# Placing the eighth slot of the weights' rings 32 bytes further on

## What was changed

Each of the three rings becomes a flat stretch of 64 bytes more than before. Slots 0 to 6 lie where they lay in it; slot 7 begins 8 float32, 32 bytes, further on. The two permanent rings (`raw` and `w_hi`; `w_lo` lies over `raw`) each push what is allocated behind them on by 64 bytes, so that address modulo 64 stays for all other tiles. No instruction is added or removed, and all counts, sizes and waits are the same.

```diff
+LEAD = 8
+LED_SLOT = 7
...
+RING = SLOTS * UNIT * P + 2 * LEAD
+
+
+class Ring:
+
+
+    def __init__(self, flat):
+        self.flat = flat
+
+    def unit(self, slot):
+        at = slot * UNIT * P + (LEAD if slot >= LED_SLOT else 0)
+        return self.flat[:, at : at + UNIT * P]
+
+    def chunk(self, slot, k):
+        return self.unit(slot)[:, k * P : k * P + P]
...
-        self.w_lo = self.over("w_lo", 0, [P, SLOTS, UNIT, P], F32R)
-        self.raw = sb("raw", [P, SLOTS, UNIT * P])
-        self.w_hi = sb("w_hi", [P, SLOTS, UNIT, P], F32R)
+        self.w_lo = Ring(self.over("w_lo", 0, [P, RING], F32R))
+        self.raw = Ring(sb("raw", [P, RING]))
+        self.w_hi = Ring(sb("w_hi", [P, RING], F32R))
...
-        p.w_hi[:, slot].rearrange("p k m -> p (k m)"), p.raw[:, slot], ACT.Copy
+        p.w_hi.unit(slot), p.raw.unit(slot), ACT.Copy
...
-        p.w_lo[:, slot].rearrange("p k m -> p (k m)"), p.raw[:, slot],
-        p.w_hi[:, slot].rearrange("p k m -> p (k m)").bitcast(F32), ALU.subtract,
+        p.w_lo.unit(slot), p.raw.unit(slot),
+        p.w_hi.unit(slot).bitcast(F32), ALU.subtract,
...
-        sp.dma_start(p.raw[:, c], w[g * SLOTS + c]).then_inc(p.sem[f"raw_full_{c}"], 16)
+        sp.dma_start(p.raw.unit(c), w[g * SLOTS + c]).then_inc(p.sem[f"raw_full_{c}"], 16)
...
-    mm(out, p.w_hi[:, slot, k], hi, start=start, stop=False, skip_group_check=skip)
-    mm(out, p.w_lo[:, slot, k], hi, start=False, stop=False, skip_group_check=skip)
-    return mm(out, p.w_hi[:, slot, k], lo, start=False, stop=stop, skip_group_check=skip)
+    mm(out, p.w_hi.chunk(slot, k), hi, start=start, stop=False, skip_group_check=skip)
+    mm(out, p.w_lo.chunk(slot, k), hi, start=False, stop=False, skip_group_check=skip)
+    return mm(out, p.w_hi.chunk(slot, k), lo, start=False, stop=stop, skip_group_check=skip)
```

More of the change, by code:

```diff
@@ L623, in first_pair @@
             start = k == 0 and not (b and one_bank)
-            mm(out, p.w_hi[:, slot, k], p.h_hi[:, k], start=start, stop=False, skip_group_check=True)
-            mm(out, p.w_lo[:, slot, k], p.h_hi[:, k], start=False, stop=False, skip_group_check=True)
+            mm(out, p.w_hi.chunk(slot, k), p.h_hi[:, k], start=start, stop=False, skip_group_check=True)
+            mm(out, p.w_lo.chunk(slot, k), p.h_hi[:, k], start=False, stop=False, skip_group_check=True)
     for b, out in enumerate(halves):
@@ L629, in first_pair @@
                 pe.wait_ge(p.sem["h_ready"], a("h_ready") - KD + k + 1)
-            ins = mm(out, p.w_hi[:, (u0 + b) % SLOTS, k], p.h_lo[:, k], start=False, stop=k == UNIT - 1,
+            ins = mm(out, p.w_hi.chunk((u0 + b) % SLOTS, k), p.h_lo[:, k], start=False, stop=k == UNIT - 1,
                      skip_group_check=True)
@@ L2059, in up_tensor @@
                     pe.wait_ge(p.sem["up_out"], a("up_out") + N_UP)
-                w_hi, w_lo = (w[:, s, 4 * b : 4 * b + 4].rearrange("p k m -> p (k m)") for w in (p.w_hi, p.w_lo))
+                w_hi, w_lo = (w.unit(s)[:, 4 * b * P : 4 * b * P + 4 * P] for w in (p.w_hi, p.w_lo))
                 mm(out, hi, w_hi, start=k == 0, stop=False)
```

## What the kernel has to compute

```python
def modulate(x, gain, shift, scale):
    return rms_norm(x, gain) * (1.0 + scale[:, None]) + shift[:, None]

def swiglu(h, w1, w3, w2):
    return (jax.nn.silu(h @ w1) * (h @ w3)) @ w2

    for l in range(DEPTH):
        mod = cond @ ada_w[l] + ada_b[l]
        sh1, sc1, g1, sh2, sc2, g2, sh3, sc3, g3 = jnp.split(mod, N_MOD, axis=-1)
        h = modulate(x, norm_ffn1[l], sh1, sc1)
        x = x + 0.5 * (1.0 + g1)[:, None] * swiglu(h, ffn1_w1[l], ffn1_w3[l], ffn1_w2[l])
        ...
```

## Where the time went without the edit

| what | before |
|---|---|
| median of 3 runs | 2904.61 us (2884.21 to 2907.83) |
| profiled execution | 2903.26 us |
| span of its one core | 2901.5 us |
| TensorE matmul busy | 2777.6 us (96%), 24636 instructions |
| VectorE busy | 2288.7 us (79%) |
| ScalarE busy | 1499.5 us (52%) |
| mean granted TensorE clock | 0.984 of full speed |
| read from HBM | 628.10 MB, 217 GB/s over the span |
| chain that ended last, by engine | TensorE 82%, VectorE 9%, ScalarE 5%, DMA 1% |

### Its profile

The page is one execution under the profiler, slowest core; times in us unless marked ns, Lnnn a source line. Parts: engine busy times, 40 slices in busy tenths (PEclk is TensorE's granted clock), DMA queues, the critical chain, the costliest instruction groups (busy, mean ns, idle before and its releaser), DMA issues.

```text
span 2901.5 us, 62065 instructions
## 1 busy us (share of the span) xinstructions
PE 2777.6 (96%) x24636; PEld 2694.8 (93%) x24636; DVE 2288.7 (79%) x3726; ACT 1499.5 (52%) x2555; POOL 450.0 (16%) x487
## 2 busy tenths in 40 slices
PE   5999989999999998999999999999999999999998
PEld 5999878999999998789999998899987999999998
DVE  7998766679978786666898988888877889777654
ACT  3435655564454475554545446544776644544642
POOL 0015012010110210200104011202046101102102
PEclk9999999999999999999999999999999999999999
DMA  8996403459968652135797884488421589676353
GB/s 337 350 360 207 153 17 117 137 181 337 365 229 289 232 177 81 60 111 188 272 350 256 317 322 156 157 329 328 162 95 59 189 304 344 216 274 211 137 183 130
DMA packets 173162, 632.28 MB, mean 218 GB/s; under 512 B 19216, under 2 KB 19600, under 8 KB 172560
## 3 DMA queue, kind: packets, MB, share of 16 engines
q1 hardware_dynamic: 124128, 450.82, 43.9%
q10 hardware_dynamic: 48816, 178.41, 17.4%
HBM read 628.10 MB, written 1.05 MB: 217 GB/s over the span
## 4 chain that ended last, share of the span: by engine, by line
PE 82%; DVE 9%; ACT 5%; issue 2%; DMA 1%; POOL 0%; ACTq 0%; DVEq 0%; SPq 0%; POOLq 0%
PE psum L608 24%; PE psum L609 24%; PE psum L610 23%; DVE w_lo L578 3%; DVE qkv L1449 1%; ACT w_hi L566 1%; DVE xl L2731 1%; DMA raw<-stream_dram 1%; PE psum L2829 1%; PE psum L2849 1%; PE psum L1830 1%; ACT h_hi L1105 1%; PE psum L2843 1%; ACT sm L2326 1%; PE psum L624 1%
## 5 line engine op out<-in xcount | busy, mean ns | idle before, releaser
L608 PE MATMUL psum<-h_hi,w_hi 128*128 128x256 f32 (+1 forms) x4464 | 1258.4, 282 | 4.8 <-DVE w_lo L578 1.9
L609 PE MATMUL psum<-h_hi,w_lo 128*128 128x256 f32 (+1 forms) x4464 | 1250.8, 280 | 0.0
L610 PE MATMUL psum<-h_lo,w_hi 128*128 128x256 f32 (+1 forms) x4464 | 1248.7, 280 | 0.0
L578 DVE TENSOR_TENSOR w_lo<-raw,w_hi 128x1024 fp32r<-128x1024 f32 x852 | 1071.8, 1262 | 158.3 <-ACT w_hi L566 157.2
L566 ACT ACTIVATE w_hi<-raw 128x1024 fp32r<-128x1024 f32 x852 | 877.3, 1055 | 371.9 <-DMA raw<-stream_dram 177.2
L608 PEld LDWEIGHTS psum<-h_hi,w_hi 128*128 128x128 f32 x4464 | 842.6, 189 | 14.3 <-DVE h_lo L1205 6.1
L609 PEld LDWEIGHTS psum<-h_hi,w_lo 128*128 128x128 f32 x4464 | 841.5, 189 | 0.8 <-issue 0.7
L610 PEld LDWEIGHTS psum<-h_lo,w_hi 128*128 128x128 f32 x4464 | 840.3, 188 | 0.0
L608 PE MATMUL psum<-u_hi,w_hi 128*128 128x256 f32 x1584 | 443.0, 280 | 2.4 <-ACT length L1162 2.4
L609 PE MATMUL psum<-u_hi,w_lo 128*128 128x256 f32 x1584 | 443.4, 280 | 0.0
L610 PE MATMUL psum<-u_lo,w_hi 128*128 128x256 f32 x1584 | 442.4, 279 | 0.0
(11 more groups left out here) (456 smaller groups left out, 3561.8 us busy)
## 6 DMA issues: line engine op xcount, KB each, us to landing
raw<-stream_dram SPq DMA_DIRECT2D x852, 512.0 KB, 4.2
ada_w<-ada_dram ACTq DMA_DIRECT2D x328, 512.0 KB, 5.5
tmp<-c_dram ACTq DMA_DIRECT2D x8, 512.0 KB, 4.3
x<-x_dram SPq DMA_DIRECT2D x1, 1024.0 KB, 10.4
ctx_x<-ctx_dram ACTq DMA_DIRECT2D x1, 1024.0 KB, 4.8
means<-means_dram ACTq DMA_DIRECT2D x1, 1024.0 KB, 6.8
out_dram<-tmp SPq DMA_DIRECT2D x4, 256.0 KB, 2.5
const<-const_dram SPq DMA_DIRECT2D x1, 785.0 KB, 13.4
```

What stands on the lines that cost most here:

```text
L578: p.nc.vector.tensor_tensor(p.w_lo[:, slot].rearrange("p k m -> p (k m)"), p.raw[:, slot], p.w_hi[:, slot].rearrange("p k m -> p (k m)").b ...
L608: mm(out, p.w_hi[:, slot, k], hi, start=start, stop=False, skip_group_check=skip)
L609: mm(out, p.w_lo[:, slot, k], hi, start=False, stop=False, skip_group_check=skip)
L610: return mm(out, p.w_hi[:, slot, k], lo, start=False, stop=stop, skip_group_check=skip)
```

## Expected

TensorE, busy without a gap in the feed-forward stretches, was taken as the bound; about 16 us saved or lost in slot 7's matmuls, likeliest close to no change with a slight lean to saving, gave 2900 us, range 2880 to 2924 us.

## Measured

New time over old: 1.0072, so slower.

The changed kernel takes 2922.39 us (median of 6 runs, 2917.63 to 2925.51), the kernel before beside it 2903.74 us (2884.21 to 2907.83). The ratio is 1.0072, 95% interval 1.0049 to 1.0096: slower by 0.7%, about 19 us. The profiled execution took 2922.74 us with a span of 2920.9 us (before 2901.5).

A forecast was written before the change was run, and what follows sets the result against it.

The forecast's parts named there:

- What moves is the phase of the weights: about 106 of the 852 units, one in eight: Slot 7's units: loaded, rounded, subtracted and read by TensorE at 32 instead of 0 modulo 64 bytes; nothing added.
- were it doubled, about 16 us lost: Slot 7's 2544 matmuls: doubling the 0.006 us excess of each loses about 16 us; removing it saves about 16 us.
- 0.113 us from one stretch: TensorE in the feed-forward stretches: matmuls start 0.113 us apart at full clock, 0.34 us for a chunk's three products.
- the part that does not scale with the clock: Each TensorE matmul: some 0.006 us, 0.113 us at 2.4 GHz against 0.107 us, half the 0.213 us at 1.2 GHz.
- the excess: Some 0.006 us of each TensorE matmul, which may come from how weights and moving tile are read.
- weights and moving tile being read together at one phase: TensorE's reads: possible source of the 0.006 us per matmul; no row was seen to say the phase matters.
- The price of slower loads into slot 7: DMA near 1500 us, 0.91 busy: loads a quarter longer make TensorE wait some 40 us, ending about 2945 us.
- The subtraction: VectorE, slot 7: 106 subtractions each 0.1 us over 1.262 us would be 11 us, most of it off the path.
- within 1%: Whole kernel: chance 0.79 for within 1%, against 0.10 for faster and 0.11 for slower by over 1%.
- a slight lean to a saving: Whole kernel: likeliest close to no change, leaning slightly to the saving; forecast 2900 us.

The follow-up runs named there:

- second profile: The kernel before run once more, unchanged, for another profile: 2905.75 us, span 2904.0 us, all feed-forward stretches at 117.78 ns.
- the gap ahead of the activations: One unused tile of 128 bytes ahead of the activations, rings unchanged, against the kernel before: 2857.31 us, ratio 0.9869 (0.9831 to 0.9906).

## Looking back

### Why the prediction was wrong

The main cause: the change moves more than the eighth slot. By the 64 bytes that each ring grows, w_hi (the ring of rounded weights) moves by 64 bytes against w_lo (the ring of remainders), and all moving tiles (the activations) by 128. Their addresses modulo 64 stay, but at the new addresses modulo 256 TensorE's matmuls have a slower rhythm, and in the changed kernel all long stretches run in it: starts 118.75 ns apart on the mean instead of 117.78 (or, in some stretches of some executions, 113.33). On some 20,770 matmuls the distances grew from 2441.5 to 2460.2 us, 18.7 us, for a span that grew by 16.9 us against a profile of the kernel before without stretches at 113.33 ns. Matmuls alone, at the same places, gave 118.75 ns with no other engine at work.

- **The step that failed** is "What moves is the phase of the weights: about 106 of the 852 units, one in eight", which put gain and loss into slot 7's 2544 matmuls and nothing into the rest. With the rings grown by 256 bytes, so that all else keeps its place modulo 256 and slot 7 alone is led (begins its 32 bytes further on), the kernel took 2905.65 us, ratio 0.9991 (0.9976 to 1.0007): nothing. With the moving tiles put back and w_hi and slot 7 left as changed, 2909.64 us, ratio 1.0005 (0.9992 to 1.0018). With the rings grown by the change's 64 bytes and no slot led, 2916.33 us, ratio 1.0029 (1.0015 to 1.0043). So the moved tiles are needed for the loss, and without the led slot there is less of it.
- **What the led slot adds** is mostly a choice between rhythms. Without it, in the one execution profiled, most long stretches ran at 117.78 ns, one at 118.67 and one at 120.00; with it all of them ran at 118.7 to 118.8. Matmuls alone at these places ran at 118.67 ns in one long sequence without a led unit, and at 118.75 with one. Slot 7's own matmuls are slower than the others only a little: 119.3 against 118.4 to 118.8 ns. By an estimate from these figures, 2544 matmuls at 1.5 ns more than before, they make about 4 us of the loss. Why the led slot brings the slow rhythm each time is not shown.
- **The size came near by accident.** The words "were it doubled, about 16 us lost" were meant for slot 7; the 19 us lost are about 1 ns on all settled matmuls, not 6 ns on one in eight.
- **One distance was taken for all.** The prediction read 0.113 us from one stretch, the faster of two kinds, and put the part that does not scale with the clock at 0.006 us. Elsewhere before ran at 117.78 ns, where the same working gives about 0.011 us, and a second profile had no stretch at 113.33. One stretch of a kernel that looks uniform does not stand for all.
- **The reason for the excess was of the right kind.** The prediction's guess was "weights and moving tile being read together at one phase", and the distance does follow the places of w_hi, w_lo and the moving tiles against one another: between 113.3 and 120.0 ns where it is steady, with nothing else changed. What happens in the read path is not shown by any run.
- **Rivals that did not act.** The price of slower loads into slot 7, some 40 us, had no working, and the loads did not slow down: the median to landing is 4.2 us before and after over all slots, and 4.3 and 4.2 us in slot 7 alone. The subtraction takes 1261 against 1262 ns. The granted clock was 1.00 in the compared stretches, and it was at half for 77.7 us after and 74.5 us in the second profile before.
- **The range** of 2880 to 2924 us held the time, and "within 1%" held (0.7%); the direction, a slight lean to a saving, was wrong.

The Trainium skill, TensorE: Matmul & The Clock Gate, section "Back-to-back issue gap", gives N / 2.4 plus about 2.5 ns at full clock as the gap of a matmul by itself, which for 256 columns is an estimate of 109.2 ns; for a stream in which every matmul has its own weight load, as here, it says that both set the spacing, and names about 81 ns at 128 columns and 131 ns at 512. It has no figure for 256 columns in such a stream; here 113.33 ns was the best that any long stretch settled at. The section "Step-by-step: what each phase is for" of the same page says that loading the next weights takes no read bandwidth from the running matmul, since each has its own port. The runs do not show the ports, but they show that the distance between equal pairs of weight load and matmul changes from 113.3 to 120.0 ns by the addresses alone, which that statement would not lead one to expect.

One false trail: two kernels with a led slot and rings grown by 128 bytes took 2845 and 2847 us, and looked like proof that the lead helps. The same rings without a led slot took 2838.88 us. The gain came from the rings' growth, which moves w_hi by 128 bytes against w_lo and the moving tiles modulo 256; matmuls alone at these places ran at 113.33 ns after both starts.

### What to carry to other kernels

A change that adds a few bytes to a tile moves every tile behind it; before its effect is put down to the edit, run the padding alone, and the edit with all other addresses kept. Where TensorE is busy without a gap, count matmuls in equal stretches of several stages: here the same instructions ran from 113.3 to 120.0 ns apart by the addresses of weights and moving tiles modulo 256, and 128 unused bytes behind each ring made the kernel 2.3% faster (2838.88 us, 0.9766). Kernels of matmuls alone named the distances of the full kernel to 0.1 ns for most places. They missed where more than one rhythm is possible: with the gap ahead of the activations the short sequences gave 113.3 ns each time, and the full kernel had stretches at 117.78 as well.

### What the runs showed of the hardware

- The distance of float32r matmuls of 128 by 256, each with its own weights, settled in the full kernels at 113.33, 117.78, 117.86 (with a led slot), 118.33, 118.67 to 118.75, 119.26 or 120.00 ns at the full granted clock, by the places of both weight tiles and of the moving tiles modulo 256. A move by 256 bytes changed nothing in the five cases tried. Short sequences of matmuls alone had means from 113.3 to 122.2 ns, not all of them steady.
- At some places more than one rhythm lasts, and the start decides: 113.3, 117.8, 113.3 and 117.8 ns at one place after four starts. The spread of one kernel's runs (2884 to 2908 us before) may come from this; no run shows it for those times.
- Faster matmuls were not always paid in full: of 87.2 us saved in distances with the rings grown by 128 bytes, 31.8 us returned as longer gaps, 24.0 of them in matmuls begun at half the granted clock. With a slot led by 64 bytes besides, 69.7 us were saved and only 7.6 us returned. That the faster pace itself brings the time at half clock is not shown.
- What remains open: why these places, why the uneven rhythms repeat after 15 or 18 matmuls, and why the led slot brings the slow one.
